# Norms in front of projections: the low part of a token block formed two blocks behind its scaled block

**Profiler page.** The page is one execution under the profiler, slowest core; times in us unless marked ns, Lnnn a source line. Parts: engine busy times, 40 slices in busy tenths (PEclk is TensorE's granted clock), DMA queues, the critical chain, the costliest instruction groups (busy, mean ns, idle before and its releaser), DMA issues.

```text
span 2389.5 us, 33477 instructions
## 1 busy us (share of the span) xinstructions
PE 2254.6 (94%) x13955; PEld 2016.7 (84%) x13955; DVE 1776.4 (74%) x1895; ACT 1223.7 (51%) x1334; POOL 53.7 (2%) x101
## 2 busy tenths in 40 slices
PE   3989999987999999999999989999799999999997
PEld 2978999976888888888888888888799898888997
DVE  5977777866998988889889747777666664556675
ACT  2623443615767767677676636422455454324553
POOL 1000000000000000000000000000000000000000
PEclk9988999987999999999999979999899999999999
DMA  9747986754999999999999926747455264244551
GB/s 302 246 160 283 333 301 213 268 191 173 378 356 353 369 353 379 335 371 368 337 378 351 333 57 180 263 143 252 151 177 194 73 163 122 71 158 131 173 193 53
DMA packets 338896, 578.55 MB, mean 242 GB/s; under 512 B 48083, under 2 KB 208811, under 8 KB 326451
## 3 DMA queue, kind: packets, MB, share of 16 engines
q1 hardware_dynamic: 324041, 474.36, 58.5%
q0 software_dynamic: 13824, 100.67, 10.9%
q10 hardware_dynamic: 873, 1.31, 0.2%
HBM read 575.26 MB, written 1.05 MB: 241 GB/s over the span
## 4 chain that ended last, share of the span: by engine, by line
PE 84%; DVE 8%; ACT 3%; DMA 2%; issue 2%; SPq 1%; DVEq 0%; ACTq 0%; POOL 0%; POOLq 0%
PE bank L542 82%; ACT arena L1417 1%; DVE w_low L1898 1%; SPq L432 1%; DMA ring<-in_w_in 1%; DVE ada_acc L1906 1%; PE bank L1196 1%; DVE arena L1906 1%; DMA ada_in<-in_ada_w 1%; DVE arena L1898 1%; ACT mix_hi L1417 1%; DVE arena L2344 1%; DVE arena L2101 1%; DVE h L1906 0%; DMA ring<-in_ffn_w_up 0%
## 5 line engine op out<-in xcount | busy, mean ns | idle before, releaser
L1898 DVE TENSOR_TENSOR w_low<-ring,moe_w_hi 128x2048 fp32r<-128x2048 f32 x264 | 594.4, 2285 | 14.6 <-ACT moe_w_hi L1417 14.2
L1417 ACT ACTIVATE moe_w_hi<-ring 128x2048 fp32r<-128x2048 f32 x264 | 505.5, 1917 | 156.7 <-DMA ring<-in_moe_w 99.7
L542 PE MATMUL bank<-moe_w_hi,hx_hi 128*128 128x512 f32 (+1 forms) x768 | 285.2, 378 | 2.0 <-DVE hx_low L1898 2.0
L542 PE MATMUL bank<-moe_w_hi,hx_low 128*128 128x512 f32 (+1 forms) x768 | 284.1, 376 | 0.0
L542 PE MATMUL bank<-h_hi,w_hi 128*128 128x256 f32 x1056 | 262.7, 287 | 10.7 <-ACT h_hi L1417 6.9
L542 PE MATMUL bank<-mix_h_hi,mix_hi 128*128 128x256 f32 (+2 forms) x848 | 254.8, 301 | 14.1 <-DVE w_low L1898 5.0
L542 PE MATMUL bank<-h_hi,w_low 128*128 128x256 f32 x1056 | 261.6, 284 | 0.0
L542 PE MATMUL bank<-mix_h_hi,w_low 128*128 128x256 f32 (+2 forms) x848 | 248.6, 293 | 0.0
L542 PE MATMUL bank<-h_low,mix_hi 128*128 128x256 f32 (+2 forms) x848 | 242.6, 292 | 0.0
L1417 ACT ACTIVATE arena<-bank 128x512 f32<-128x512 f32 (+2 forms) x174 | 91.3, 525 | 268.0 <-PE bank L542 264.6
L542 PEld LDWEIGHTS bank<-h_hi,w_hi 128*128 128x128 f32 x1056 | 202.1, 191 | 12.4 <-issue 8.0
(11 more groups left out here) (190 smaller groups left out, 4403.3 us busy)
## 6 DMA issues: line engine op xcount, KB each, us to landing
ring<-in_moe_w SPq DMA_DIRECT2D x264, 1024.0 KB, 6.2
ada_in<-in_ada_w POOLq DMA_DIRECT2D x96, 1024.0 KB, 7.5
ring<-in_w_in SPq DMA_DIRECT2D x56, 1024.0 KB, 5.4
ring<-in_ffn_w_up SPq DMA_DIRECT2D x44, 1024.0 KB, 7.7
ring<-in_ffn_w SPq DMA_DIRECT2D x33, 1024.0 KB, 6.8
ring<-in_ffn_w_down SPq DMA_DIRECT2D x22, 1024.0 KB, 4.9
ring<-in_w_out SPq DMA_DIRECT2D x16, 1024.0 KB, 5.5
ring<-in_w_br_mla SPq DMA_DIRECT2D x4, 1024.0 KB, 5.0
```

What stands on the lines that cost most here:

```text
L542: ins = nc.tensor.matmul(out, lhsT, rhs, start=start, stop=stop, skip_group_check=shared)
L1417: return nc.scalar.activation(out, in_, f, **kw)
L1898: return nc.vector.tensor_tensor(out, a, b, op)
```

**Old kernel.**

| | us |
|---|---|
| time, median of 3 executions (lowest to highest) | 2400.46 (2397.96 to 2403.44) |
| the profiled execution's own time | 2391.27 |
| its span in the profile | 2389.5 |
| TensorE busy | 2254.6 (94%) |
| VectorE busy | 1776.4 (74%) |
| ScalarE busy | 1223.7 (51%) |
| mean granted TensorE clock, share of full speed | 0.957 |

**Task.**

```python
def rms_norm(x, g):
    x32 = x.astype(jnp.float32)
    y = x32 * lax.rsqrt(jnp.mean(jnp.square(x32), axis=-1, keepdims=True) + EPS)
    return (y * g.astype(jnp.float32)).astype(x.dtype)

def modulate(h, shift, scale):
    return h * (1.0 + scale) + shift
...
        h = modulate(rms_norm(x, norm_mix_g[layer]), sh_m, sc_m)
        mix = hybrid_mixer(h, w_in[layer], ...)
        x = x + gt_m * mix
        h = modulate(rms_norm(x, norm_ffn_g[layer]), sh_f, sc_f)
        f = swiglu(h, ffn_w1[j], ffn_w3[j], ffn_w2[j])   # the second layer: a mixture of experts
        x = x + gt_f * f
```

**Patch.**

`split_h` handles one block instead of eight. `norm` gets it as an argument and calls it for block `kb - 2` behind the multiply of block `kb`, so that VectorE's order is h0 h1 h2 l0 h3 l1 h4 l2 h5 l3 h6 l4 h7 l5 l6 l7 instead of h0 to h7, l0 to l7. `columns` becomes a list; in the first layer's feed-forward norm the second `modulation` (the columns of the gate), which stood between the multiplies and the low parts, now comes ahead of the multiplies. It waits for TensorE's result in bank 0 and sets that bank free.

```diff
-            def split_h(norms, hi, c0):
-
-                for kb in range(KB):
-                    dve.wait_ge(s["h_ready"], norms * KB + kb + 1)
-                    stt(h_low[:, kb, :], h[:, kb, :], mod[:, c0 + kb:c0 + kb + 1], hi[:, kb, :].bitcast(F32),
-                        ALU.add, ALU.subtract).then_inc(s["h_lo"], 1)
-
-            def norm(scale, out, inc, columns=None, mixer=()):
+            def split_h(norms, hi, c0, kb):
+
+                dve.wait_ge(s["h_ready"], norms * KB + kb + 1)
+                stt(h_low[:, kb, :], h[:, kb, :], mod[:, c0 + kb:c0 + kb + 1], hi[:, kb, :].bitcast(F32),
+                    ALU.add, ALU.subtract).then_inc(s["h_lo"], 1)
+
+            def norm(scale, out, inc, columns=None, mixer=(), split=None):
...
-                if columns:
-                    modulation(*columns)
-                for kb in range(KB):
-                    stt(out[:, kb, :], x[:, kb, :], scale[:, kb:kb + 1], region(2048, T), ALU.mult, ALU.mult)\
-                        .then_inc(s[inc], 1)
+                for c in columns or ():
+                    modulation(*c)
+                for kb in range(KB + 2):
+                    if kb < KB:
+                        stt(out[:, kb, :], x[:, kb, :], scale[:, kb:kb + 1], region(2048, T), ALU.mult, ALU.mult)\
+                            .then_inc(s[inc], 1)
+                    if split and kb >= 2:
+                        split_h(*split, kb - 2)
...
-            norm(scale_a[:, 1, :], h, "norm_mul", columns=(0, 4 * KB, 5 * KB, 7))
-            modulation(0, 5 * KB, MODS, 0)
-            split_h(1, h_hi, 24)
+            norm(scale_a[:, 1, :], h, "norm_mul", columns=((0, 4 * KB, 5 * KB, 7), (0, 5 * KB, MODS, 0)),
+                 split=(1, h_hi, 24))
             ffn(0, 1)
             modulation(1, 0, 2 * KB, 0)
-            norm(scale_a[:, 0, :], h, "norm_mul", mixer=(("rgx", 1, 0), ("rgx", 1, 1)))
-            split_h(2, mix_h_hi, 0)
+            norm(scale_a[:, 0, :], h, "norm_mul", mixer=(("rgx", 1, 0), ("rgx", 1, 1)), split=(2, mix_h_hi, 0))
             low(("rgx", 1, 1))
             mixer1(1)
...
-            norm(scale_a[:, 1, :], h, "norm_mul")
-            split_h(5, h_hi, 24)
+            norm(scale_a[:, 1, :], h, "norm_mul", split=(5, h_hi, 24))
             conv_ffn(0, F0["conv0"])
```

More of the change, by code:

```diff
@@ L2612, in _ @@
             start()
-            norm(scale_a[:, 0, :], h, "norm_mul", columns=(0, 0, 2 * KB, 0), mixer=(("rgx", 0, 0), ("rgx", 0, 1)))
-            split_h(0, mix_h_hi, 0)
+            norm(scale_a[:, 0, :], h, "norm_mul", columns=((0, 0, 2 * KB, 0),), mixer=(("rgx", 0, 0), ("rgx", 0, 1)),
+                 split=(0, mix_h_hi, 0))
             low(("rgx", 0, 1))
@@ L2631, in _ @@
             modulation(2, 0, 2 * KB, 0)
-            norm(scale_a[:, 0, :], h, "norm_mul", mixer=(("kr", 0, 0), ("cq", 0, 0)))
-            split_h(4, mix_h_hi, 0)
+            norm(scale_a[:, 0, :], h, "norm_mul", mixer=(("kr", 0, 0), ("cq", 0, 0)), split=(4, mix_h_hi, 0))
             low(("cq", 0, 0))
             mixer2(0)
-            norm(scale_a[:, 1, :], h, "norm_mul")
-            split_h(5, h_hi, 24)
+            norm(scale_a[:, 1, :], h, "norm_mul", split=(5, h_hi, 24))
             conv_ffn(0, F0["conv0"])
             modulation(3, 0, 2 * KB, 0)
-            norm(scale_a[:, 0, :], h, "norm_mul", mixer=(("kr", 1, 0), ("cq", 1, 0)))
-            split_h(6, mix_h_hi, 0)
+            norm(scale_a[:, 0, :], h, "norm_mul", mixer=(("kr", 1, 0), ("cq", 1, 0)), split=(6, mix_h_hi, 0))
             low(("cq", 1, 0))
             mixer2(1)
-            norm(scale_a[:, 1, :], h, "norm_mul")
-            split_h(7, h_hi, 24)
+            norm(scale_a[:, 1, :], h, "norm_mul", split=(7, h_hi, 24))
             conv_ffn(1, F0["conv1"])
```

**Effect.** Change in run time: +0.49%.

| | before | after |
|---|---|---|
| time, median of 20 executions each (lowest to highest), us | 2393.45 (2386.09 to 2403.44) | 2407.82 (2397.16 to 2417.70) |
| ratio, with its 95% interval | | 1.0049 (1.0036 to 1.0062) |
| span of the profiled execution, us | 2389.5 | 2409.2 |
| mean granted clock of TensorE in it | 0.957 | 0.951 |

The change makes the kernel slower by 0.49%, 11.7 us of 2393.45, with an interval of 8.6 to 14.8 us. (The two medians alone lie 14.4 us apart, which is inside that interval.) The two profiled executions lie 19.7 us apart, more than the medians, so the spans can't be compared as they stand; what follows goes stage by stage, counted from each norm's reciprocal on VectorE.

What follows compares the result with a forecast made beforehand. In front of a projection TensorE was taken to wait for VectorE and ScalarE, with VectorE the limit throughout the mixer norms. Terms 2.8 + 1.4 + 2.9 = 7.1 us slower gave 2407.5 us, range 2401 to 2414.

Steps and rivals of the forecast that it cites:

- The mechanism: VectorE in front of a projection: still sixteen operations of about 0.41 us, but the eighth scaled block thirteenth, 2.0 us later.
- The two later feed-forward norms: Last high part comes later, then 18 matmuls at 0.13 us: high pass ends 1.4 us later, twice, 2.8 us.
- would mostly be hidden in waiting: TensorE's clock in the high pass: whether new gaps lower it further was left open; a low stretch would cost little.
- way to no loss: TensorE's clock is up again when all blocks are there, and the later wait for weights swallows the rest: 2400 us.
- The first layer's feed-forward norm: Second modulation now ahead of the multiplies, which begin at about 206.7, not 203.35; high pass ends 2.9 us later.
- The mixer norms: Narrow unit first: no change; 256-wide unit first: low matmuls no longer hidden add 0.3 to 1.1 us, 1.4 for two.
- The sum: Whole kernel: later feed-forward norms 2.8, mixer norms 1.4, first layer's feed-forward norm 2.9, together 7.1 us slower.

**Why the prediction had the direction right and its terms wrong in size.**

The main cause of the measured loss (0.49%, 11.7 us, interval 8.6 to 14.8) is that the feed-forward norms hand TensorE its operands later: VectorE's low parts, which nobody waited for, now stand between the scaled blocks, which TensorE waits for, and the pauses that this leaves hold TensorE's clock at its lower level through most of the pass. With this order in the three feed-forward norms alone the kernel took 2405.40 us, 0.57% more than before (0.37 to 0.78%); with it in the four mixer norms alone, 2391.46 us, no change (0.9986 to 1.0013).

**The mechanism** was forecast: sixteen operations of 0.41 us either way, but the eighth scaled block as the thirteenth of them, 2.0 us later. The trace after has it so: in the last layer's norm the last multiply starts 4.76 us behind the first; before, all eight were over in 3.25 us, the last of them begun 2.8 us behind the first.

**The two later feed-forward norms** were forecast to lose 1.4 us each, on the step that 18 matmuls at 0.13 us follow the last high part, and that a low clock "would mostly be hidden in waiting". This step failed. In three kernels with the old order there, the high pass ended on average 8.7 us (third layer) and 8.3 us (last layer) behind the reciprocal, in two with the new order 11.2 and 11.4: 2.5 and 3.1 us later. About half of it is the clock. In the changed kernel's last layer TensorE gets two matmuls' worth of operands every 0.79 us and pauses in between, its granted clock stays at 0.50 through all 8.67 us of the pass, and the 18 matmuls from the last block on take 4.01 us, not the 2.3 of the forecast. When ten repeated matmuls in each norm filled those pauses, the clock was back at 1.00, the same stretch took 2.26 us, and both norms' passes ended at 9.88 us: 1.3 and 1.5 us regained. The rest, 1.2 and 1.5 us, is the late operands, about the 1.4 that was forecast. The forecast's way to no loss was that the clock would be up again once all blocks had come; with the new order it was not. The whole kernel with the pauses filled took 0.30% more than before, rather than 0.49% (the intervals, 0.19 to 0.42 and 0.36 to 0.62, just overlap; the rows of the passes don't).

**The first layer's feed-forward norm** was forecast at 2.9 us, the dearest, since the second modulation's wait moved ahead of the multiplies. It lost 3.5 us (means of two kernels each: 12.6 to 16.2), but the modulation is the smaller part: moved ahead alone, it starts the multiplies 3.2 us later, TensorE's first matmul only 0.9 us later, since that had to wait for the modulation's bank anyway, and ends the high pass 0.6 to 1.8 us later, by the trace it is compared with. The order with its clock is the rest: with it, the pass ends another 2.1 to 2.5 us later, and 1.0 us of that came back when the pauses were filled.

**The mixer norms** were forecast to cost 1.4 us, where a wide unit comes first. Changed alone they cost nothing that the time shows, but the interval, 3.3 us faster to 3.1 slower, doesn't rule the 1.4 out. The traces show a delay in the first layer, where a wide unit comes first: behind its first eight matmuls with low parts, TensorE goes on 11.7 to 12.3 us behind the reciprocal in the three kernels with the new order there, 9.0 to 10.3 in the three with the old. What becomes of it isn't shown. Where the narrow unit comes first, the next unit waits for its weights' low part, which VectorE forms behind all sixteen operations and so at the old time. In the last layer that unit began 9.49 us behind the reciprocal in every trace with the old order; with the new it began at 9.49 once and at 9.9 twice, one of these in the changed kernel's own trace and at the low clock, so the change isn't always free there.

**The sum** was 7.1 us, which lies below the interval of the measured loss; the three feed-forward norms measure 3.5 + 2.5 + 3.1 = 9.1 us, inside it. That the forecast time of 2407.5 us lies so near the measured 2407.82 is luck: the loss was forecast too small, and the kernel before itself came out lower, at 2393.45 instead of 2400.46 us, when more executions were taken. What of the 11.7 us lies beyond 9.1 isn't assigned; it is within the measurement's interval. The wait for weights that the changed kernel's trace shows in the first feed-forward part wasn't there in the traces of the feed-forward norms alone or with the pauses filled. The start is open too: the first norm's sums began at 46.7 and 46.9 us in the traces of the two kernels with all seven norms changed, at 42.3 before and at 43.9 to 44.2 in the other three, one execution each; whether the change delays the start isn't shown.

**What to carry to other kernels.**

Before two passes on an engine are interleaved, ask which of the two its consumer waits for: work that nobody waited for must not be put between results that somebody does. And where the consumer is TensorE and gets its work in drips, there can be a second price: what is still to do when the last operand arrives may run at the lower clock. Price that remainder at both levels, and look in the trace at which level the clock stands there.

**What the hardware showed.**

That pauses of 0.2 to 0.3 us keep TensorE's clock down was not expected. In the last layer's feed-forward norm TensorE had been idle for 3.46 us ahead of the pass, with either order. Fed without pauses by the old order (with the mixer norms alone changed), it was back at full speed 2.8 us after its first matmul. With two matmuls every 0.79 us and pauses between them, in the changed kernel, the granted clock was 0.50 until 2196.2 us, 9.6 us after the first matmul, and well after the last pause. With the feed-forward norms alone changed the clock was still at full speed for the first 0.95 us of the pass, then fell, and came back only 0.5 us before the pass ended; in the kernel before, where it also fell behind the first matmul, it was back 1.4 us before the end of a pass of 5.67 us. The Trainium skill, in "TensorE: Matmul & The Clock Gate", section "Part 1: The HAM clock gate", under "What's actually happening", says that "the default state is throttled, and activity releases the throttle"; the run with the pauses filled agrees: with more matmuls and nothing else changed, the clock over the middle of the pass was 0.88 instead of 0.50.
